# The first head group's output projection by seven products, and the first stage's angles and split moved

## The chip, the core and the metric

The kernel runs on one core of a Trainium2 chip. The metric is the device time of one execution in microseconds; a lower one is better. The engines are named as in the profile: PE (TensorE's matmuls) and PEld (its weight loads), DVE (VectorE), ACT (ScalarE), POOL (GpSimd) and SP (SyncE, which issues most DMAs).

## What is computed

Two blocks of a model follow each other on a sequence of 512 positions of width 1024. The change lies in the first one, which has two layers. Cut to what matters here:

```python
for l in range(2):
    h = x @ w_in[l]                                   # 1024 -> 6048 columns
    hg_q, hg_f, hg_i, hg_gate, ..., mem_q, mem_gate = split(h)
    y_hg  = hgrn2(hg_q, hg_f, hg_i, lower_bounds[l])   # 8 heads of 128, gated recurrence
    y_mla = latent_attention(...)                      # uses cos, sin of the positions
    y_mem = memory_attention(mem_q, mem, w_mem_k[l], w_mem_v[l])
    y = concat([y_hg * silu(hg_gate), y_mla * silu(..), y_mem * silu(mem_gate)])
    y = y @ w_out[l]                                   # 2048 -> 1024
    x = layernorm(2 ** 0.5 * x + y) * ln_g[l] + ln_b[l]
# the second block follows: two gated feed-forwards, neighbourhood attention, pooling
```

`hgrn2` uses f = lb + (1 - lb) sigmoid(z), the keys (1 - lb) sigmoid(-z), the values hg_i, and a state that is carried over chunks of the sequence.

## The kernel before

Everything is in 32-bit floats. A product of two matrices is made of three matmuls per tile, on a high part of each operand (rounded to the matmul's float type) and a low part (the rest): high x high, low x high, high x low. Weights come as units of up to four tiles of 128x512. SP loads a unit into one of two buffers `raw`, ACT casts its tiles into `wh` (line 1428), POOL makes `wl` = `raw` - `wh` (line 999), and PE takes the tiles from a ring of three units. ACT prepares a unit two ahead of the one that PE works on. SP loads a buffer anew when the lows of its last user are done.

All engines walk the same list `plan`, built from line 540 on. Its entries are a `Block` (one matrix product, whose pieces are the banks of PSUM of each unit), a `Seven` (below), and a `Phase` (anything else), whose slots hold pieces of blocks that PE runs between the phase's own matmuls. Every engine issues its instructions in the order of the list; semaphores that count steps and bank readings hold them together. A block names who reads its banks out of PSUM (`evac`, `engine`).

The first block's layer starts with the recurrence's heads in two groups of four (`for g in range(2)`, line 575). For each group the list has: the gate product ("forget", read by ACT as two sigmoids into `FG` and `K`, lines 1453 and 1454), the phase `forget` (DVE scales `FG` and `K` of each head by the lower bounds, lines 2196 and 2197), the values' product (copied by DVE into `V`, line 1912), nine `level` phases, and four phases that turn keys, update states, read out and normalize. A `level` is 128 small matmuls on PE into banks 4 to 7 (line 1267), which DVE reads in two halves and then multiplies `Q`, `K` and `FG` by each other (lines 2249 to 2251); the next level on PE waits for that, half by half. Between the levels PE runs pieces of other products, two per level: in the first group the values, the output gate and the next queries; in the second group the output gate, the output projection of the first group (`out_blocks(l, 0)`, two blocks of 512 columns, read by DVE into `xs` as alpha * xs + bank, line 1918) and the latent product. After each group the phase `transpose` turns the gated output `G` into `yh` (ACT, line 1532) and `yl` (DVE, line 2095), the operand of the output projection.

`Seven` is a product by Strassen's scheme in seven products instead of eight, used so far in the feed-forwards of the second block:

```python
SEVEN = (("a11", "b11", (0, 0)), ("a12", "b21", (0, 0)), ("s2", "t2", (0, 1)), ("s1", "t1", (1, 1)),
         ("s3", "t3", (1, 1)), ("s4", "b22", (0, 1)), ("a22", "t4", (1, 0)))
```

Each row has a half of the activations (256 positions by half of the depth), a half of the weights, and the quarter of the result into which the sum so far is read. The s are sums of halves that DVE makes and splits into high and low parts (`split_first`, `split_second`, lines 1812 to 1823); the t are four weight sums that DVE makes (`weight_sums`, line 1891; the plan entry `Sums` places them). The 14 banks of such a block have keys 0 to 13, two per row of the table. They lie in banks 4 to 7 of PSUM, and the products run on within a bank: a row's matmuls on a bank wait until DVE has read the row before on the same bank (line 1877).

The first stage, ahead of the layers, makes the memory's keys and values of both layers (`w_mk`, `w_mv`). In it stand the phases `setup` (the lower bounds), `angles` (the positions' angles on DVE, sine and cosine on ACT, lines 2037 to 2061 and 1506, 1507), `split_x` (the two halves of x into high and low parts, line 1519 on ACT, 2078 on DVE) and `rope_table` (four transposes of the table of cosines, line 1159, copied by ACT).

Of the kernel before, what the change touches and what calls it, by code (L numbers as in the profile page):

```python
# [38 lines left out]
P = 128  # L39
SEQ = 512  # L40
D = 1024
# [25 lines left out]
class Block:  # L67
# [3 lines left out]
    def __init__(self, w, ktiles, width, kind, operand, evac, engine, arg=None, banks=4, late=False):  # L71
# [6 lines left out]
        self.by_columns = False  # L78
# [92 lines left out]
class Phase:  # L171
# [4 lines left out]
    def __init__(self, kind, pe=0, act=0, dve=0, slots=1, writes=None, free_running=False, src=None, tiles=0,  # L176
# [6 lines left out]
        self.together = False  # L183
# [191 lines left out]
def build(nc, x, x_t, mem_t, positions, w_in, w_uq, w_uk, w_uv, w_mk, w_mv, w_out, ln_g, ln_b, cols_in,  # L375
# [3 lines left out]
    with ctx:  # L379
# [76 lines left out]
        rope_nat = area(B * 2, T, 128)  # L456
# [99 lines left out]
        for l in range(DEPTH):  # L556
# [9 lines left out]
            mem_queries = blk(MEM_Q_OFF, 512, "tr", "scaled", "act", (q_mem, -MEM_SCALE), late=True)  # L566
            for g in range(2):
                add(blk(HG_OFF[1] + 512 * g, 512, "tr", "forget", "act", None))
                add(Phase("forget", dve=1, layer=l, group=g))
# [5 lines left out]
                else:  # L575
                    add(values)
# [20 lines left out]
                transpose(G, 4, "y", col("hg_gain", l))  # L597

# [46 lines left out]

        def ffn(wg, wu, wd, gains, by_columns=False):
# [5 lines left out]
            sevens_of = [Seven(w_cols(wd, c, width // P, 0, D), width // P, i == 0) for i, (c, width) in enumerate(chunks[:-1])]  # L652
            for i, (c, width) in enumerate(chunks):
# [4 lines left out]
                elif i:  # L658
                    add(Part(sevens_of[i - 1], 0, 1, 2) if i == last else sevens_of[i - 1])
                add(Block(w_cols(wu, 0, KD, c, width), KD, width, "tr", "x", "times_gate", "dve", i == last,  # L660
                          banks=width // P))
                if i == last:
# [4 lines left out]
                if i == 1:  # L667
                    sevens_of[0].turn_over = True
# [215 lines left out]
        def weight_half(b, name):  # L884
# [4 lines left out]
                    "b22": second[:, h:2 * h, :], "t1": sums[:, 0, 0:h, :], "t2": sums[:, 1, 0:h, :],  # L889
                    "t4": sums[:, 2, 0:h, :]}[name]  # L890
# [112 lines left out]
        def _(pe):  # L1003
# [55 lines left out]
            def seven_piece(pc):  # L1059
# [3 lines left out]
                s = key // 2  # L1063
                if p == 0:
# [25 lines left out]
            for e in plan:  # L1090
# [13 lines left out]
                if e.kind == "level" and e.level == 0:  # L1104
# [3 lines left out]
                    wait(pe, act_evac, e.evac_before[0])  # L1108
# [1412 lines left out]
```

## Time and profile before

| | us |
|---|---|
| median of 3 runs | 2090.19 (2088.51 to 2090.87) |
| the profiled execution | 2089.43 |
| its span, first to last instruction | 2087.6 |
| PE busy | 2060.0 |
| POOL busy | 949.1 |
| DVE busy | 1055.5 |
| ACT busy | 819.0 |

The profile is of one execution. A matmul's record runs from its start to its modelled end, and matmuls overlap, so the spacing of two starts is what one costs. Idle time of an engine is named with what ended it, in brackets behind a row of the timeline.

### The profile page before, as it was taken

Reading aid. Unit: us, or ns where it says so; the run is one execution under the profiler, and the core shown is the slowest. Engines: PE = TensorE matmul, PEld = TensorE weight load, DVE = VectorE, ACT = ScalarE, POOL = GpSimd, SP = SyncE. Lnnn points to the kernel's source line nnn. Section 1 sums busy time; section 2 is a strip of 40 time slices with the busy share of each in tenths; the row PEclk is TensorE's granted clock in tenths of the full one; section 3 lists DMA queues with packets and bytes.
Section 4 is the critical chain, followed back from the end, with each engine's and each line's share of the span. In section 5 each row is a group of like instructions: output and inputs, shape, how many; then the busy total and the mean of one; then the engine's idle time right before and its main releaser. Section 6 shows DMA issues by size and latency. Waiting matters only on the chain.

```text
span 2087.6 us, 33796 instructions
## 1 busy us (share of the span) xinstructions
PE 2060.0 (99%) x13712; PEld 1718.9 (82%) x13712; DVE 1055.5 (51%) x1861; ACT 819.0 (39%) x1665; POOL 949.1 (45%) x734
## 2 busy tenths in 40 slices
PE   7999999999999999999999999999999999999998
PEld 7878888778978888778888888888888898888886
DVE  6273465535564375634564554443432537534574
ACT  5423325554424234555523232344523433233245
POOL 4643433232443533222457656643445337676533
PEclk9999999999999999999999999999999999999999
DMA  6522223122321212213133333333132223333322
GB/s 237 178 82 81 78 69 100 43 76 66 101 83 62 98 59 71 62 61 111 55 111 120 100 100 101 112 118 100 61 104 99 81 81 120 103 121 101 101 71 91
DMA packets 98684, 196.69 MB, mean 94 GB/s; under 512 B 3680, under 2 KB 12256, under 8 KB 98144
## 3 DMA queue, kind: packets, MB, share of 16 engines
q1 hardware_dynamic: 95072, 183.25, 26.9%
q10 hardware_dynamic: 3456, 11.27, 1.6%
q8 instruction: 109, 1.79, 0.3%
q14 instruction: 47, 0.39, 0.1%
HBM read 192.41 MB, written 2.10 MB: 93 GB/s over the span
## 4 chain that ended last, share of the span: by engine, by line
PE 58%; ACT 1%; DVE 1%; issue 0%; DVEq 0%
PE ps L1049 15%; PE ps L1051 15%; PE ps L1050 15%; PE ps L1077 3%; PE ps L1079 3%; PE ps L1078 3%; PE ps L1190 1%; PE ps L1330 1%; PE ps L1198 0%; PE ps L1207 0%; PE ps L1353 0%; PE ps L1373 0%; PE ps L1362 0%; PE ps L1243 0%; PE ps L1225 0%
## 5 line engine op out<-in xcount | busy, mean ns | idle before, releaser
L999 POOL TENSOR_TENSOR wl<-raw,wh 128x512 fp32r<-128x512 f32 (+2 forms) x676 | 877.5, 1324 | 1034.1 <-ACT wh L1428 1024.7
L1428 ACT CAST wh<-raw 128x512 fp32r<-128x512 f32 (+2 forms) x692 | 378.6, 604 | 615.2 <-PE ps L1051 440.4
L1049 PE MATMUL ps<-xh,wh 128*128 128x512 f32 (+1 forms) x1376 | 514.2, 374 | 1.7 <-issue 1.7
L1051 PE MATMUL ps<-xh,wl 128*128 128x512 f32 (+1 forms) x1376 | 508.8, 370 | 0.0
L1050 PE MATMUL ps<-xl,wh 128*128 128x512 f32 (+1 forms) x1376 | 508.5, 370 | 0.0
L1049 PEld LDWEIGHTS ps<-xh,wh 128*128 128x128 f32 x1376 | 259.3, 188 | 47.2 <-issue 4.5
L1051 PEld LDWEIGHTS ps<-xh,wl 128*128 128x128 f32 x1376 | 259.1, 188 | 44.3
L1050 PEld LDWEIGHTS ps<-xl,wh 128*128 128x128 f32 x1376 | 259.3, 188 | 42.3
L1049 PE MATMUL ps<-wh,xh 128*128 128x512 f32 (+1 forms) x608 | 238.9, 393 | 0.4 <-issue 0.4
L1050 PE MATMUL ps<-wl,xh 128*128 128x512 f32 (+1 forms) x608 | 234.4, 386 | 0.0
L1051 PE MATMUL ps<-wh,xl 128*128 128x512 f32 (+1 forms) x608 | 234.4, 385 | 0.0
L1877 DVE TENSOR_TENSOR side<-side,ps 128x512 f32<-128x512 f32 x124 | 84.2, 686 | 115.3 <-PE ps L1079 115.3
L1049 PEld LDWEIGHTS ps<-wh,xh 128*128 128x128 f32 x608 | 114.1, 188 | 22.8 <-issue 1.5
L1051 PEld LDWEIGHTS ps<-wh,xl 128*128 128x128 f32 x608 | 114.1, 188 | 21.7
L1050 PEld LDWEIGHTS ps<-wl,xh 128*128 128x128 f32 x608 | 114.2, 188 | 20.4 <-issue 0.2
L1049 PE MATMUL ps<-wh,yh 128*128 128x512 f32 x304 | 123.3, 406 | 2.2 <-POOL wl L999 2.0
L1051 PE MATMUL ps<-wh,yl 128*128 128x512 f32 x304 | 118.8, 391 | 0.0
L1050 PE MATMUL ps<-wl,yh 128*128 128x512 f32 x304 | 118.5, 390 | 0.0
L999 POOL TENSOR_TENSOR wl<-work,wh 128x512 fp32r<-128x512 f32 x54 | 71.9, 1352 | 79.8 <-ACT wh L1428 79.8
L1930 DVE TENSOR_TENSOR work<-ps,work 128x512 f32<-128x512 f32 x36 | 24.6, 689 | 160.3 <-PE ps L1051 160.3
L1428 ACT CAST wh<-work 128x512 fp32r<-128x512 f32 x54 | 32.0, 617 | 129.0 <-DVE work L1891 105.7
L1449 ACT ACTIVATE work<-ps 128x512 f32<-128x512 f32 x76 | 45.6, 600 | 73.9 <-PE ps L1051 73.8
(304 smaller groups left out, 2978.4 us busy)
## 6 DMA issues: line engine op xcount, KB each, us to landing
raw<-w_in SPq DMA_DIRECT2D x58, 1024.0 KB, 5.2
raw<-w_out SPq DMA_DIRECT2D x20, 1024.0 KB, 5.1
raw<-f1g SPq DMA_DIRECT2D x10, 1024.0 KB, 5.1
raw<-f1u SPq DMA_DIRECT2D x10, 1024.0 KB, 5.1
raw<-f1d SPq DMA_DIRECT2D x10, 1024.0 KB, 5.0
raw<-f2g SPq DMA_DIRECT2D x10, 1024.0 KB, 5.1
raw<-f2u SPq DMA_DIRECT2D x10, 1024.0 KB, 5.1
raw<-f2d SPq DMA_DIRECT2D x10, 1024.0 KB, 5.1
```

What stands on the lines that cost most here:

```text
L999: pool.tensor_tensor(wl[s], source(u, k), wh[s].bitcast(F32), ALU.subtract).then_inc(low_done, 1)
L1049: pe.matmul(o, still[0], move[0], start=k0 + k == 0, stop=False)
L1050: pe.matmul(o, still[0], move[1], start=False, stop=False)
L1051: mm = pe.matmul(o, still[1], move[0], start=False, stop=k0 + k == b.ktiles - 1)
L1077: pe.matmul(o, sh, mh, start=k == 0 and s in CHAIN_FIRST, stop=False, skip_group_check=True)
L1078: pe.matmul(o, sh, ml, start=False, stop=False, skip_group_check=True)
L1079: mm = pe.matmul(o, sl, mh, start=False, stop=k == h - 1, skip_group_check=True)
L1190: mm = pe.matmul(ps[:, 4 + h, 0:width], q_heads[:, 2 * p + h, cut], k_heads[:, p, h, 0:width], start=True, stop=True)
L1428: act.copy(wh[:, v % 3, k, 0:width], source(v, k)).then_inc(high_done, 1)
L1449: ins = act.activation(b.arg[:, j, :], src, ACT.Silu)
L1877: ins = dve.tensor_tensor(dst, dst, src, ALU.add)
L1930: dve.tensor_tensor(hidden[:, j, :], src, SG[:, j, :], ALU.mult).then_inc(dve_evac, 1)
```

## The change

The output projection of the first group becomes a `Seven` and runs as one block on PE, right behind the second group's gate product and ahead of the levels. The second group's values move from before the levels into their slots, where the output projection was. The four transposed tiles go to `v_n` as plain floats, DVE makes the halves and their parts from there, and the readings go into `xs`, with the factor alpha on the first reading of each quarter. The scalings of the phase `forget` of the second group stand between the readings of the block, one head ahead of keys 0, 2, 4 and 6. Level 0 waits for all bank readings on DVE.

In the first stage both halves of `split_x` move behind the second layer's memory keys, `angles` moves behind its memory values, and `rope_table` behind the first gate product.

The core of the diff:

```diff
@@ class Seven
-        self.half, self.turn_over = ktiles // 2, False
+        self.half, self.turn_over, self.rescale = ktiles // 2, False, False
+        self.turned, self.forget = None, None
...
@@ the first stage in the plan
             if l:
+                add(Phase("split_x", act=2, dve=2, free_running=True))
                 add(Phase("split_x", act=2, dve=2, first_head=2, writes="x", free_running=True))
...
-            if l == 0:
-                add(Phase("angles", act=2, dve=3))
-                add(Phase("split_x", act=2, dve=2, free_running=True))
-        add(Phase("rope_table", pe=1, act=1, free_running=True))
+        add(Phase("angles", act=2, dve=3))
...
@@ a layer in the plan
+            out_first = Seven(w_cols(w_out[l], 0, 4, 0, D), 4, True)
+            out_first.rescale = True
+            out_first.hidden, out_first.s3, out_first.t = v_n, area(0, 2, 256), (
+                V[:, 0:2, :], V[:, 2:4, :], area(512, 2, 512))
             for g in range(2):
-                add(blk(HG_OFF[1] + 512 * g, 512, "tr", "forget", "act", None))
-                add(Phase("forget", dve=1, layer=l, group=g))
+                forget_gate = blk(HG_OFF[1] + 512 * g, 512, "tr", "forget", "act", None)
+                add(forget_gate)
+                if l == 0 and g == 0:
+                    add(Phase("rope_table", pe=1, act=1, free_running=True))
+                if g:
+                    add(Sums(out_first))
+                forget = Phase("forget", dve=1, layer=l, group=g)
+                if g == 0:
+                    add(forget)
...
-                    add(values)
+                    out_first.forget, forget.inside, forget.block = forget, True, forget_gate
+                    add(out_first)
+                    add(forget)
...
-                    beside([gate] + out_blocks(l, 0) + [ahead], *((ph, 2) for ph in levels[:8]), (turn, 2),
-                           (states, 1), (read, 1), (gated, 4))
+                    values.over = True
+                    beside([values, gate, ahead], *((ph, 2) for ph in levels[:8]), (turn, 2), (states, 1), (read, 1),
+                           (gated, 4))
...
                 transpose(G, 4, "y", col("hg_gain", l))
+                if g == 0:
+                    plan[-1].seven, out_first.turned = out_first, plan[-1]
+                    plan[-1].counts = 4, 4, 0
...
@@ PE, a piece of a Seven, and level 0
+                if key == 0 and b.turned:
+                    pe.wait_ge(act_step, b.turned.act + 4)
...
                     wait(pe, act_evac, e.evac_before[0])
+                    wait(pe, dve_evac, e.evac_before[1])
...
@@ ACT, transpose
-                    dest = operand[e.dest][0]
+                    dest = e.seven.hidden if e.seven else operand[e.dest][0]
...
@@ DVE
-                dst, src = facc[:, p + 2 * row, n * 512:(n + 1) * 512], ps[:, b.bank(key), :]
-                if b.arg and (row, n) not in [x[2] for x in SEVEN[:s]]:
+                dst, src = (xs if b.rescale else facc)[:, p + 2 * row, n * 512:(n + 1) * 512], ps[:, b.bank(key), :]
+                if b.rescale and (row, n) not in [x[2] for x in SEVEN[:s]]:
+                    ins = dve.scalar_tensor_tensor(out=dst, in0=dst, scalar=ALPHA, in1=src, op0=ALU.mult, op1=ALU.add)
+                elif b.arg and (row, n) not in [x[2] for x in SEVEN[:s]]:
...
+            def forget_head(e, h):
+                if e.inside:
+                    dve.wait_ge(act_evac, e.block.evacs[h])
+                hh = 4 * e.group + h
+                lb, om = (lower[:, e.layer, i, hh:hh + 1] for i in (0, 1))
+                dve.tensor_scalar(FG[:, h, :], FG[:, h, :], om, lb, ALU.mult, ALU.add)
+                ins = dve.tensor_scalar(K[:, h, :], K[:, h, :], om, None, ALU.mult)
+                if h == 3:
+                    step_done(ins)
...
+                if isinstance(e, Seven) and e.forget:
+                    for pc in e.pieces():
+                        if pc[0].key(pc) in (0, 2, 4, 6):
+                            forget_head(e.forget, e.key(pc) // 2)
+                        read_bank(pc)
+                    continue
...
+                    if e.seven:
+                        dve.wait_ge(act_step, e.act + 4)
+                        split_first(e.seven)
+                        split_second(e.seven)
+                        continue
```

Where `split_first` and the others took a half's size they now take the block, which names its own areas; the feed-forwards' blocks get theirs by a function `activated`. Their instructions stay the same.

How the instructions stand. First ACT in the first stage, from the lower bounds' exponential on (`wh<-raw` are the casts of weights, four to a unit; `trig` the sine and cosine, `xh` the parts of x). Before:

```order
L1503 ACTIVATE stat<-stat 128x16
L1428 CAST wh<-raw 128x512 x8
L1506 ACT_TABLE_LOAD
L1506 ACTIVATE trig<-work 128x64
L1507 ACTIVATE trig<-work,cols 128x64
L1519 CAST xh<-work 128x1024 x2
L1428 CAST wh<-raw 128x512 x8
L1519 CAST xh<-work 128x1024 x2
```

After:

```order
L1531 ACTIVATE stat<-stat 128x16
L1456 CAST wh<-raw 128x512 x16
L1547 CAST xh<-work 128x1024 x4
L1456 CAST wh<-raw 128x512 x8
L1534 ACT_TABLE_LOAD
L1534 ACTIVATE trig<-work 128x64
L1535 ACTIVATE trig<-work,cols 128x64
```

The eight casts of the second layer's memory values now follow the eight before them directly, and the table load and the sines stand behind the first gate product's casts.

Second DVE in the second group, from the first group's transposes to level 0 (`work<-work,lower` are the scalings of the heads, `work<-ps` of line 1912 the values' copies, line 2220 the reading of level 0). Before:

```order
L2095 SCALAR_TENSOR_TENSOR yl<-ps,cols,yh 128x512 x4
L2196 TENSOR_SCALAR work<-work,lower 128x512
L2197 TENSOR_SCALAR work<-work,lower 128x512
L2196 TENSOR_SCALAR work<-work,lower 128x512
L2197 TENSOR_SCALAR work<-work,lower 128x512
L2196 TENSOR_SCALAR work<-work,lower 128x512
L2197 TENSOR_SCALAR work<-work,lower 128x512
L2196 TENSOR_SCALAR work<-work,lower 128x512
L2197 TENSOR_SCALAR work<-work,lower 128x512
L1912 COPY work<-ps 128x512 x4
L2220 TENSOR_TENSOR work<-ps,cols 128x512
```

After, from the weight sums (line 1922; the 18 operations on the halves stand ahead of them) to the eighth reading of the block:

```order
L1922 TENSOR_TENSOR work<-raw 128x1024
L1922 TENSOR_TENSOR raw<-raw 128x1024
L1922 TENSOR_TENSOR work<-raw,work 128x1024 x2
L2016 TENSOR_SCALAR work<-work,lower 128x512
L2017 TENSOR_SCALAR work<-work,lower 128x512
L1904 SCALAR_TENSOR_TENSOR xs<-xs,ps 128x512 x2
L2016 TENSOR_SCALAR work<-work,lower 128x512
L2017 TENSOR_SCALAR work<-work,lower 128x512
L1908 TENSOR_TENSOR xs<-xs,ps 128x512 x2
L2016 TENSOR_SCALAR work<-work,lower 128x512
L2017 TENSOR_SCALAR work<-work,lower 128x512
L1904 SCALAR_TENSOR_TENSOR xs<-xs,ps 128x512 x2
```

A head's two scalings now stand ahead of every second pair of the first readings.

Third PE at the start of the second group's level 0, with what its instructions wait for. Before, behind the values' last matmuls:

```order
L1049 MATMUL ps<-wh,xh 128x512
L1050 MATMUL ps<-wl,xh 128x512
L1051 MATMUL ps<-wh,xl 128x512
L1267 MATMUL ps<-work 32x64 [waits act_evac,dve_step,act_step]
L1267 MATMUL ps<-work 32x64 x63
```

After, behind the last bank of the seven products:

```order
L1104 MATMUL ps<-wh,yh 128x512 [waits dve_evac]
L1105 MATMUL ps<-wl,yh 128x512
L1106 MATMUL ps<-wh,yl 128x512
L1104 MATMUL ps<-wh,yh 128x512
L1105 MATMUL ps<-wl,yh 128x512
L1106 MATMUL ps<-wh,yl 128x512
L1295 MATMUL ps<-work 32x64 [waits act_evac,dve_evac,dve_step,act_step]
L1295 MATMUL ps<-work 32x64 x63
```

The level follows the seven products and waits for DVE's readings of banks, which it did not name before.

## Rows read from the trace of the kernel before

**Rows 1.** Page, part 1: busy us, share of the span, instructions of each engine.

```profile
PE 2060.0 (99%) x13712; PEld 1718.9 (82%) x13712; DVE 1055.5 (51%) x1861; ACT 819.0 (39%) x1665; POOL 949.1 (45%) x734
```

**Rows 2.** Timeline (start us, us, instruction, idle before): second group's values, PE and DVE.

```profile
217.13 0.39 PE L1049 MATMUL ps<-wh,xh 128*128 128x512 f32 x1
...
238.66 0.39 PE L1051 MATMUL ps<-wh,xl 128*128 128x512 f32 x1
238.98 0.43 PE L1267 MATMUL ps<-work 128*32 128x64 f32 x16
...
239.09 0.69 DVE L1912 COPY work<-ps 128x512 f32<-128x512 f32 x1 [2.03 <-PE ps L1051]
```

**Rows 3.** Stretches, one Strassen block: stretch, length, PE, PEld, DVE, ACT, POOL, clock, DMA.

```profile
1176.76:1195.80 19.04, 19.04 (x85) 15.77 (x84) 8.93 (x13) 8.18 (x15) 14.36 (x12) 1.00 0.22 63
```

**Rows 4.** Timeline, first stage: PE, ACT and DVE around 40 to 48 us.

```profile
47.58 0.47 PE L1049 MATMUL ps<-wh,yh 128*128 128x512 f32 x1 [1.96 <-POOL wl L999]
...
41.19 1.28 ACT L1506 ACT_TABLE_LOAD   x1 [4.22 <-DVE work L2051]
...
44.77 0.62 ACT L1428 CAST wh<-raw 128x512 fp32r<-128x512 f32 x1
...
40.86 0.22 DVE L2051 SCALAR_TENSOR_TENSOR work<-work 128x64 f32<-128x64 f32 x1
```

**Rows 5.** Timeline, ACT, SP and POOL around the first group's transposes.

```profile
195.83 2.42 ACT L1532 ACTIVATE yh<-ps,cols 128x512 fp32r<-128x512 f32 x4 [0.23 <-issue]
...
189.97 0.37 SPq L980 DMA_DIRECT2D raw<-w_in  x1
...
198.84 5.04 POOL L999 TENSOR_TENSOR wl<-raw,wh 128x512 fp32r<-128x512 f32 x4 [8.89 <-ACT wh L1428]
```

**Rows 6.** Timeline, DVE's halves and sums in a feed-forward, and POOL beside them.

```profile
1155.93 0.69 DVE L1823 TENSOR_TENSOR work<-work 128x512 f32<-128x512 f32 x1
...
1162.81 0.41 DVE L1812 CAST yh<-work 128x512 fp32r<-128x512 f32 x1
...
1166.83 1.21 DVE L1891 TENSOR_TENSOR work<-raw 128x1024 f32<-128x1024 f32 x1
...
1169.10 1.21 DVE L1891 TENSOR_TENSOR work<-raw,work 128x1024 f32<-128x1024 f32 x1
...
1155.95 6.38 POOL L999 TENSOR_TENSOR wl<-raw,wh 128x512 fp32r<-128x512 f32 x4 [4.84 <-ACT wh L1428]
```

**Rows 7.** Timeline, ACT at the second group's gate product.

```profile
209.23 1.28 ACT L1453 ACT_TABLE_LOAD   x1 [2.11 <-PE ps L1051]
210.53 0.60 ACT L1453 ACTIVATE work<-ps 128x512 f32<-128x512 f32 x1
```

**Rows 8.** Timeline, DVE's scalings of the second group's heads, and POOL beside them.

```profile
219.11 1.53 DVE L2197 TENSOR_SCALAR work<-work,lower 128x512 f32<-128x512 f32 x1
...
224.85 0.47 DVE L2197 TENSOR_SCALAR work<-work,lower 128x512 f32<-128x512 f32 x1
...
219.00 5.65 POOL L999 TENSOR_TENSOR wl<-raw,wh 128x512 fp32r<-128x512 f32 x4 [1.43 <-ACT wh L1428]
```

**Rows 9.** Timeline, DVE's readings of a Strassen block's 14 banks, and POOL.

```profile
1124.71 9.33 DVE L1877 TENSOR_TENSOR side<-side,ps 128x512 f32<-128x512 f32 x14 [10.40 <-PE ps L1079]
...
1130.03 10.06 POOL L999 TENSOR_TENSOR wl<-raw,wh 128x512 fp32r<-128x512 f32 x8 [1.21 <-ACT wh L1428]
```

**Rows 10.** Timeline, first group's fourth level: PE, DVE and POOL.

```profile
127.11 0.74 PE L1267 MATMUL ps<-work 128*32 128x16 f32 x64
129.12 0.74 PE L1267 MATMUL ps<-work 128*32 128x16 f32 x64 [1.28 <-DVE work L2251]
...
121.78 1.72 DVE L2249 TENSOR_TENSOR work<-work 128x512 f32<-128x512 f32 x1
...
128.46 0.61 DVE L2251 TENSOR_TENSOR work<-work 128x256 f32<-128x256 f32 x1
...
118.33 6.31 POOL L999 TENSOR_TENSOR wl<-raw,wh 128x512 fp32r<-128x512 f32 x4 [8.08 <-ACT wh L1428]
```

More of the change, by code:

```diff
@@ L182, in __init__ @@
         self.slots = [[] for _ in range(slots)]
-        self.together = False
+        self.together = self.inside = False
+        self.seven = None
 class Load:
@@ L644, in load_gains, with activated @@
             add(Load(*pairs))
+        def activated(w, ktiles, first):
+            b = Seven(w, ktiles, first)
+            b.hidden, b.s3, b.t = hidden, hidden_s3, [sums[:, i] for i in range(3)]
+            return b
         def ffn(wg, wu, wd, gains, by_columns=False):
@@ L661, in ffn @@
                           banks=width // P))
+                plan[-1].splits_for = sevens_of[i] if i < last else None
                 if i == last:
@@ L888, in weight_half @@
             return {"b11": first[:, 0:h, :], "b21": first[:, h:2 * h, :], "b12": second[:, 0:h, :], "t3": second[:, 0:h, :],
[L889 to L890 removed]
+                    "b22": second[:, h:2 * h, :], "t1": b.t[0][:, 0:h, :], "t2": b.t[1][:, 0:h, :],
+                    "t4": b.t[2][:, 0:h, :]}[name]
         def source(u, k):
@@ L1799, in after, with hidden_half @@
                 dve.wait_ge(dve_chain, n)
-            def hidden_half(name, h):
+            def hidden_half(b, name):
+                h = b.half
                 if name == "s3":
-                    return hidden_s3[:, 0:h, :]
+                    return b.s3[:, 0:h, :]
                 row, col_ = {"a11": (0, 0), "a12": (0, 1), "a21": (1, 0), "a22": (1, 1), "s1": (1, 0), "s2": (0, 0),
                              "s4": (0, 1)}[name]
-                return hidden[:, col_ * h:(col_ + 1) * h, 256 * row:256 * row + 256]
@@ L1809, in half_high, with half_low @@
-            def half_high(name, h):
+                return b.hidden[:, col_ * h:(col_ + 1) * h, 256 * row:256 * row + 256]
+            def half_high(b, name):
                 s = [x[0] for x in SEVEN].index(name)
-                return noted(dve.tensor_copy(half_parts(s, h)[0], hidden_half(name, h)))
-            def half_low(name, h):
+                return noted(dve.tensor_copy(half_parts(s, b.half)[0], hidden_half(b, name)))
+            def half_low(b, name):
                 s = [x[0] for x in SEVEN].index(name)
-                high_part, low_part = half_parts(s, h)
-                dve.tensor_tensor(low_part, hidden_half(name, h), high_part.bitcast(F32), ALU.subtract).then_inc(
+                high_part, low_part = half_parts(s, b.half)
+                dve.tensor_tensor(low_part, hidden_half(b, name), high_part.bitcast(F32), ALU.subtract).then_inc(
@@ L1837, in split_first, with split_a11, split_s3 @@
+            def split_a11(b):
+                after(half_high(b, "a11"))
+                half_low(b, "a11")
+            def split_s3(b):
+                after(combined(b, "s3", "a11", "a21", ALU.subtract))
+                after(half_high(b, "s3"))
+                half_low(b, "s3")
+            def split_first(b):
+                a11 = half_high(b, "a11")
+                s3 = combined(b, "s3", "a11", "a21", ALU.subtract)
                 after(a11)
-                half_low("a11", h)
+                half_low(b, "a11")
@@ L2009, in _ @@
                     weight_sums(e.block)
+                    continue
+                if e.inside:
                     continue
@@ L2193, in _ @@
                     for h in range(4):
-                        hh = 4 * e.group + h
-                        lb, om = (lower[:, e.layer, i, hh:hh + 1] for i in (0, 1))
-                        dve.tensor_scalar(FG[:, h, :], FG[:, h, :], om, lb, ALU.mult, ALU.add)
-                        ins = dve.tensor_scalar(K[:, h, :], K[:, h, :], om, None, ALU.mult)
-                    step_done(ins)
+                        forget_head(e, h)
                 elif e.kind == "level" and e.level == 0:
```

67 lines of the change are left out of this document (30 added, 37 removed).

## Prediction

> **What bounds the kernel now.** I read the page's first part first: TensorE (PE) has a matmul in flight for 2060.0 of 2087.6 us [rows 1]. So a removed matmul is worth its spacing, and a new wait of PE is worth its whole length; the other engines cost nothing until PE waits for them. A plain 128x512 matmul takes its place on PE every 0.2266 us: the second group's values start at 217.13 and their 96th matmul starts at 238.66, 21.53 / 95 [rows 2]. The Strassen matmuls of the feed-forward cost the same: 84 of them from 1176.76 until the next block, 19.04 us [rows 3]. The timeline of the first 60 us has one long hole, 1.96 us before 47.58 [rows 4]. The other engines are read at the places where the change puts work: VectorE (DVE) and GpSimd (POOL) around the second group.
>
> **The change part by part.**
>
> *Matmuls.* Per layer the first group's output projection is 2 blocks x 4 k-tiles x 4 banks x 3 = 96 matmuls; by Strassen's scheme it is 7 products x 2 banks x 2 k-tiles x 3 = 84. Two layers: 24 x 0.2266 = **-5.44 us**. Every one of them lies on PE's path, so nothing of this is hidden.
>
> *First stage.* PE's hole at 47.58 was released by POOL's low part, that one waited for ScalarE's (ACT) cast at 44.77, and ACT had stood still 4.22 us for DVE's small angle operations, then loaded its sine table and split half of x [rows 4]. The change lets ACT make those casts directly behind the previous ones, and takes angles and both splits later. The hole should go: **-2.0 us**. What is late next is x's split, which the first gate block needs when PE ends the memory values, about 2 us earlier than now. If it holds PE there, up to 2.0 us comes back, so this term lies between -2.0 and 0; I take the end -2.0, since ACT has nothing to wait for between its casts and the split. The angles stand behind the memory values, with a gate block of about 22 us ahead of the table's transposes as cover.
>
> *Halves and sums.* DVE now makes 18 operations on the halves after the transposes and 4 weight sums, before the Strassen block. I use the before's clock. ACT's four copies of the transposed tiles end at 195.83 + 2.42 = 198.25, and POOL has four lows from 198.84 [rows 5]. In the feed-forward the same operations show both speeds [rows 6]: with POOL at its four lows (6.38 us), DVE made one operation free and four slow ones from 1155.93 to 1162.81; the eight behind them took 4.02 us (1162.81 to 1166.83), and a sum takes 1.135 us (1166.83 to 1169.10 for two). So here five operations, the last of them slow, run until POOL is done at about 205.5, the remaining thirteen take about 5.9 us, to 211.4, and three sums end at 211.4 + 3.4 = 214.8. The second weight load was issued at 189.97 [rows 5], so it is no limit. ACT waits with its next cast for these three sums, and with it the gate's activations that stand behind it in its queue. From 214.8: cast 0.6, table load 1.28, two activations of 0.6 [rows 7], cast, and a POOL low of about 1.3 end near 220, while PE needs that tile at 217.13 + 24 x 0.2266 = 222.6. Cover 2.6 us; priced at nothing.
>
> *Forget heads between the evacuations.* This is the term that I trust least. DVE makes two scalings per head ahead of pairs of bank readings. PE may begin the products on a bank only after the bank's last reading: key 8 (a bank of the block's pieces, 1.36 us each) needs key 4's, key 10 needs key 6's. A reading from PSUM costs 0.67 us even under POOL: 14 in 9.33 us [rows 9]. A scaling costs 0.46 us alone, but while POOL runs it takes 1.44 us: four of them from 219.11 to 224.85 [rows 8]. POOL has 10 lows of the block and then those of the values, so it is busy throughout. Key 1's matmuls end at about 220.0 (217.13 + 12 x 0.2266, and 0.16 for the last one's tail), so it is read by 220.75; then come three heads and five readings until key 6: 220.75 + 5 x 0.67 + 3f, with f the price of a head. PE wants key 10 at 217.13 + 60 x 0.2266 = 230.75. So PE waits 3f - 6.65. Alone f is 0.92 and the wait is nothing; with both scalings slow f is 2.88 and it is 2.0 us. The first scaling of a head falls somewhere within a low and waits for a part of it, so I take f = 2.65: **+1.3 us per layer**, between 0 and 2.0.
>
> *Level 0 behind the block.* Level 0 uses the same four banks, so PE must wait until DVE has read the last one; nothing stands between them on PE. Now the level follows at once: 238.66 to 238.98, 0.32 us. With the wait: the matmul's 0.39, DVE's start 0.04 behind it and 0.69 for a reading [rows 2], about 0.05 back, so 1.17 - 0.32 = **+0.85 us per layer**. A DVE that is behind at key 13 would add to it.
>
> *Values in the levels.* The values now fill levels 0 to 3, as in the first group. There PE waits 1.28 us inside the fourth level: POOL's four lows from 118.33 make DVE's two multiplications slow, and the last one of that pair ends at 128.46 + 0.61 = 129.07, while PE's first half of the level ended at 127.11 + 0.74 = 127.85 [rows 10]. In the second group the lows come about 2.5 us later against the levels, one operation more is slow, and one copy of a values bank fewer stands before PE's release. The before has no such hole in its second group. I take **+1.2 us per layer**, between 0 and 2.0.
>
> *The rest.* Eight readings into xs with the factor alpha become 14 (in the block), and the lows and casts grow by six tiles per layer, on POOL and ACT, which are 45% and 39% busy [rows 1]; their price is in the three terms above. The rope table's transposes and copies only change place. SP's loads keep their order; the two behind the block wait for the sums as well, with two units of cover.
>
> **Sum.** -5.44 - 2.0 + 2 x (1.3 + 0.85 + 1.2) = -5.44 - 2.0 + 6.7 = **-0.75 us**. The profiled execution took 2089.43, 0.76 under the median of 2090.19, so the median goes to 2089.4.
>
> **A rule against it.** DVE's scalings stretch from 0.46 to 1.44 us beside POOL's lows, and readings from PSUM don't [rows 8, 9]. The Trainium skill, SBUF — State Buffer, section Who interferes with whom, says that a DVE instruction in a two-port mode or with two SBUF inputs and a GpSimd instruction take one pair of ports by turns, the later one blocked until the first has finished. Taken at its word each scaling would wait for a whole low. The rows show less than that for a run of scalings; it is the second rival below.
>
> **The rivals.** The result is a small difference of gains and waits, so each rival is one of these terms at its end.
>
> *Everything is covered.* The heads wait little for POOL and level 3 is released in time: only level 0's wait is left. -5.44 - 2.0 + 1.7 = -5.7, 2084.5. For it: the feed-forward's blocks run at full pace with POOL busy 14 us of 19 [rows 3]. Against it: no head stands between their readings.
>
> *Each scaling waits for a whole low (slower).* A low alone is 1.26 (5.04 / 4 [rows 5]) and a scaling 0.47, so f is 2 x 1.73 = 3.46, PE waits 3 x 3.46 - 6.65 = 3.7 per layer, and the fourth level's wait goes to its end, 2.0: -5.44 - 2.0 + 2 x (3.7 + 0.85 + 2.0) = +5.7, 2095.9, slower. It decides from f of about 3.2. For it: heads and readings alternate, so that each head meets a fresh low. Against it: the four scalings in a row at 1.44 [rows 8].
>
> *The first stage gives nothing.* The hole goes to the first gate block, since DVE's split of x runs beside POOL's lows: +2.0 on the forecast, 2091.4. This is the case in which half of the change doesn't do what it says.
>
> **How the numbers follow.** Forecast 0.52, everything covered 0.25, whole lows 0.12, first stage idle 0.11. The change has to move the time by 0.2%, 4.2 us (about what a measurement of this kernel can tell from none), to show: below 2086.0 or above 2094.4. The forecast's own range is 2086 to 2093, with 0.03 of it below and 0.01 above. Faster 0.28, the same 0.59, slower 0.13. The range reaches to the first rival and most of the way to the second: 2084.2 to 2095.2.
>
> **What would show it.** In the profile after: 24 fewer 128x512 matmuls; PE without a hole before the memory values of the second layer; the first Strassen pair of each layer without a wait; a wait of PE of about 0.8 us before level 0 of the second group, in both layers; one of about 1.3 us between the eighth and the eleventh bank of the block, with DVE's scalings at 1.4 us beside POOL; and one of about 1.2 us within the fourth level. If the scalings stand at 0.5 us, the first rival holds. A hole at the second Strassen pair, waiting for a POOL low, would mean that the sums end later than 214.8 by more than the 2.6 us of cover; this I don't expect, and it would add its length twice. If PE waits for DVE's x split before the first gate, the first-stage term is wrong.

## The result and the profile after

The changed kernel takes 2096.14 us (median of 7 runs, 2095.26 to 2096.35) where the kernel before takes 2089.24 beside it: a ratio of 1.003, 95% interval 1.0021 to 1.0039. It is slower by 6.9 us; the forecast was 2089.4, "the same", with a range that ended at 2095.2.

The profiled execution has a span of 2094.3 us. The page's first part (busy us, share, instructions) shows 24 matmuls fewer than [rows 1] and 2.7 us less of a busy PE, in a span that is 6.7 us longer: PE stands still more.

```profile
PE 2057.3 (98%) x13688; PEld 1714.7 (82%) x13688; DVE 1100.2 (53%) x1909; ACT 824.4 (39%) x1677; POOL 971.1 (46%) x746
```

**First stage.** The stretch from 25 to 60 us (stretch, length, then PE, PEld, DVE, ACT, POOL busy, clock, DMA share, GB/s) has no room left for the hole of [rows 4]; no wait of PE is listed from 25 to 102 us.

```profile
25.00:60.00 35.00, 34.98 (x200) 30.59 (x199) 27.79 (x36) 19.10 (x33) 23.14 (x16) 1.00 0.66 224
```

From the first matmul to the first group's level 0 it is 97.86 us before (7.82 to 105.68) and 95.76 after (7.56 to 103.32): 2.10 us gained, and kept (the first experiment below).

**The Strassen block** (84 matmuls) runs from 214.74 to level 0's first matmul at 239.42, in the second layer from 697.75 to 722.48. The timeline of PE (start, duration, instruction, idle before and its releaser) has five waits in the first of these:

```profile
215.87 0.39 PE L1106 MATMUL ps<-wh,zl 128*128 128x512 f32 x1
...
221.43 0.47 PE L1104 MATMUL ps<-wh,zh 128*128 128x512 f32 x1 [1.09 <-issue]
...
224.64 0.47 PE L1104 MATMUL ps<-wh,yh 128*128 128x512 f32 x1 [0.23 <-issue]
...
228.75 0.47 PE L1104 MATMUL ps<-wh,yh 128*128 128x512 f32 x1 [1.11 <-issue]
...
232.86 0.47 PE L1104 MATMUL ps<-wh,yh 128*128 128x512 f32 x1 [1.11 <-issue]
...
239.42 1.99 PE L1295 MATMUL ps<-work 128*32 128x64 f32 x128 [0.87 <-DVE xs L1904]
```

The four marked "issue" stand ahead of keys 4, 6, 8 and 10, each of which needs DVE's reading of the key four before it. The profile names no releaser for them; DVE's timeline in the same stretch does it better. L2016 and L2017 are the two scalings of a head, L1904 and L1908 readings of banks.

```profile
215.90 0.55 DVE L2016 TENSOR_SCALAR work<-work,lower 128x512 f32<-128x512 f32 x1 [1.83 <-ACT work L1482]
216.37 0.48 DVE L2017 TENSOR_SCALAR work<-work,lower 128x512 f32<-128x512 f32 x1
220.64 1.28 DVE L1904 SCALAR_TENSOR_TENSOR xs<-xs,ps 128x512 f32<-128x512 f32 x2 [3.79 <-PE ps L1106]
221.84 0.66 DVE L2016 TENSOR_SCALAR work<-work,lower 128x512 f32<-128x512 f32 x1
222.43 1.52 DVE L2017 TENSOR_SCALAR work<-work,lower 128x512 f32<-128x512 f32 x1
223.86 1.27 DVE L1908 TENSOR_TENSOR xs<-xs,ps 128x512 f32<-128x512 f32 x2
225.06 1.56 DVE L2016 TENSOR_SCALAR work<-work,lower 128x512 f32<-128x512 f32 x1
226.54 1.51 DVE L2017 TENSOR_SCALAR work<-work,lower 128x512 f32<-128x512 f32 x1
227.97 1.27 DVE L1904 SCALAR_TENSOR_TENSOR xs<-xs,ps 128x512 f32<-128x512 f32 x2
229.17 1.56 DVE L2016 TENSOR_SCALAR work<-work,lower 128x512 f32<-128x512 f32 x1
230.66 1.51 DVE L2017 TENSOR_SCALAR work<-work,lower 128x512 f32<-128x512 f32 x1
232.09 1.27 DVE L1904 SCALAR_TENSOR_TENSOR xs<-xs,ps 128x512 f32<-128x512 f32 x2
...
226.30 2.89 POOL L1023 TENSOR_TENSOR wl<-work,wh 128x512 fp32r<-128x512 f32 x2
229.16 5.39 POOL L1023 TENSOR_TENSOR wl<-raw,wh 128x512 fp32r<-128x512 f32 x4
```

Two things hold DVE up. The scalings cost about 1.5 us each beside POOL's lows, as feared; the three heads between readings take 2.02 (221.84 to 223.86), 2.91 and 2.92 us. And DVE stands still 3.79 us before its *first* reading, with PE named as the releaser. That name can't be right: key 0's last matmul is the one at 215.87 and was over at 216.26, 4.4 us before the reading. The reading waits for several semaphores, and ACT's timeline (L1481 and L1482 are the forget gate's two activations of a bank) suggests what came last:

```profile
212.85 0.62 ACT L1456 CAST wh<-work 128x512 fp32r<-128x512 f32 x1 [14.92 <-DVE work L1922]
213.49 1.28 ACT L1481 ACT_TABLE_LOAD   x1
214.78 0.60 ACT L1481 ACTIVATE work<-ps 128x512 f32<-128x512 f32 x1
...
219.21 0.65 ACT L1481 ACTIVATE work<-ps 128x512 f32<-128x512 f32 x1
219.70 0.65 ACT L1482 ACTIVATE work<-ps 128x512 f32<-128x512 f32 x1
```

ACT begins the forget gate's activations only behind the cast of the third sum, at 212.85, and alternates two activations with one cast; the last bank is done at 219.70 + 0.65 = 220.35. DVE's first reading of a block goes through `settle_before`, which asks for *all* evacuations (readings of banks) of the blocks ahead, the forget gate's four among them. So key 0 is read 0.3 us behind ACT's last activation; the experiments below test this.

**The fourth level** now waits as the first group's does in [rows 10]: 1.40 us, behind two multiplications of 1.78 and 1.59 us beside four lows in a row. Rows of PE, DVE, POOL and ACT:

```profile
262.97 0.74 PE L1295 MATMUL ps<-work 128*32 128x16 f32 x64 [1.40 <-DVE work L2307]
...
256.55 1.78 DVE L2306 TENSOR_TENSOR work<-work 128x512 f32<-128x512 f32 x1
258.37 1.59 DVE L2307 TENSOR_TENSOR work<-work 128x256 f32<-128x256 f32 x1
...
262.30 0.61 DVE L2307 TENSOR_TENSOR work<-work 128x256 f32<-128x256 f32 x1
262.82 0.68 DVE L1946 COPY work<-ps 128x512 f32<-128x512 f32 x1
...
254.78 6.33 POOL L1023 TENSOR_TENSOR wl<-raw,wh 128x512 fp32r<-128x512 f32 x4 [6.18 <-ACT wh L1456]
...
254.09 1.14 ACT L1456 CAST wh<-raw 128x512 fp32r<-128x512 f32 x2 [12.25 <-PE ps L1075]
```

### The profile page after: what moved, and what is told of

It reads as the page before. It is cut to its first block, busy times and chain, and to the rows that moved or that the text cites. A ratio compares the mean times of both kernels' runs of the same rounds, so it can differ in the third digit from the quotient of the medians.

```text
span 2094.3 us, 33849 instructions
## 1 busy us (share of the span) xinstructions
PE 2057.3 (98%) x13688; PEld 1714.7 (82%) x13688; DVE 1100.2 (53%) x1909; ACT 824.4 (39%) x1677; POOL 971.1 (46%) x746
## 4 chain that ended last, share of the span: by engine, by line
PE 57%; ACT 1%; DVE 1%; DMA 0%; issue 0%; DVEq 0%; ACTq 0%
PE ps L1073 15%; PE ps L1075 15%; PE ps L1074 15%; PE ps L1106 3%; PE ps L1104 3%; PE ps L1105 3%; PE ps L1218 1%; PE ps L1358 1%; PE ps L1226 0%; PE ps L1235 0%; PE ps L1381 0%; PE ps L1401 0%; PE ps L1390 0%; PE ps L1271 0%; PE ps L1253 0%
## 5 line engine op out<-in xcount | busy, mean ns | idle before, releaser
L1908 DVE TENSOR_TENSOR side<-side,ps 128x512 f32<-128x512 f32 x124 | 84.2, 686 | 115.4 <-PE ps L1106 115.4
L1023 POOL TENSOR_TENSOR wl<-work,wh 128x512 fp32r<-128x512 f32 x66 | 89.1, 1368 | 103.6 <-ACT wh L1456 103.6
L1456 ACT CAST wh<-work 128x512 fp32r<-128x512 f32 x66 | 39.5, 624 | 159.9 <-DVE work L1922 136.0
L1073 PE MATMUL ps<-wh,yh 128*128 128x512 f32 x240 | 97.3, 405 | 0.5 <-ACT work L1479 0.5
L1075 PE MATMUL ps<-wh,yl 128*128 128x512 f32 x240 | 93.8, 391 | 0.0
L1074 PE MATMUL ps<-wl,yh 128*128 128x512 f32 x240 | 93.5, 390 | 0.0
```

Source lines behind the costliest of these rows:

```text
L1023: pool.tensor_tensor(wl[s], source(u, k), wh[s].bitcast(F32), ALU.subtract).then_inc(low_done, 1)
L1073: pe.matmul(o, still[0], move[0], start=k0 + k == 0, stop=False)
L1074: pe.matmul(o, still[0], move[1], start=False, stop=False)
L1075: mm = pe.matmul(o, still[1], move[0], start=False, stop=k0 + k == b.ktiles - 1)
L1456: act.copy(wh[:, v % 3, k, 0:width], source(v, k)).then_inc(high_done, 1)
L1908: ins = dve.tensor_tensor(dst, dst, src, ALU.add)
```

## The experiments

The kernel before itself had medians between 2089.2 and 2090.8 beside these kernels, so small differences are read from the traces. For the block the comparison is its length, first matmul to level 0's first matmul, layer by layer.

### Half of the change: the first stage alone

```
-        rope_nat = area(B * 2, T, 128)
+        rope_nat = area(B * 6, T, 128)
...
 if l:
+    add(Phase("split_x", act=2, dve=2, free_running=True))
     add(Phase("split_x", act=2, dve=2, first_head=2, writes="x", free_running=True))
...
-            if l == 0:
-                add(Phase("angles", act=2, dve=3))
-                add(Phase("split_x", act=2, dve=2, free_running=True))
-        add(Phase("rope_table", pe=1, act=1, free_running=True))
+        add(Phase("angles", act=2, dve=3))
...
                 add(blk(HG_OFF[1] + 512 * g, 512, "tr", "forget", "act", None))
+                if l == 0 and g == 0:
+                    add(Phase("rope_table", pe=1, act=1, free_running=True))
```

> The kernel before with the first-stage part of the change alone (both splits of x behind the second layer's memory keys, angles behind its values, the rope table behind the first gate product); the second group is as before. Theory: the changed kernel's levels begin 2.1 us earlier against its first matmul than before's, and nothing takes that back, so this kernel takes 2089.24 - 2.1 = 2087.1 us. Rival: the hole moves to a place behind the first group, and the time stays at 2089.2.

2087.76 us, ratio 0.9989 (0.9981 to 0.9998): by the medians 1.4 us less than the kernel before beside it (2089.17). In the trace the first matmul stands 95.76 us before level 0, as in the changed kernel, 2.10 less than before. The first stage is a gain of its own, so the other part of the change costs more than the whole: about 8.4 us.

### What holds the block: two suspects, apart and together

First the wait goes: DVE's first reading of the block no longer asks for the forget gate's four evacuations.

```
-        def settle_before(eng, e):
+        def settle_before(eng, e, but=0):
...
-            wait(eng, act_evac, e.evac_before[0])
+            wait(eng, act_evac, e.evac_before[0] - but)
...
-                    settle_before(dve, b)
+                    settle_before(dve, b, 4 if b.kind == "seven" and b.rescale else 0)
```

> The changed kernel, but VectorE's first reading of the Strassen block waits for the evacuations up to the forget gate's own four, no longer for those four as well (each scaling of a head still waits for its own). Theory (late first reading): that wait holds VectorE 3.8 us, so that its readings run some 3.6 us late, and TensorE's four waits in the block, 4.18 us a layer, shrink to what the scalings alone cost, about 1.5 us: 2096.1 - 2 x 2.7 = 2090.8 us. Rival (scalings alone): VectorE has to do the same work between the readings, so the waits move but their sum stays: 2096 us.

2090.65 us, 5.5 less than the changed kernel. Key 1 is now read by 217.86 + 0.69 = 218.55, and in the first layer one wait of PE is left, ahead of key 10:

```profile
217.86 0.69 DVE L1904 SCALAR_TENSOR_TENSOR xs<-xs,ps 128x512 f32<-128x512 f32 x1 [0.19 <-PE ps L1106]
...
230.23 0.47 PE L1104 MATMUL ps<-wh,yh 128*128 128x512 f32 x1 [1.11 <-issue]
```

Then, with the wait in place, the kernel leaves out the scalings (a tiny operation keeps the count of steps):

```
+                if e.inside:
+                    if h == 3:
+                        step_done(dve.tensor_scalar(FG[:, 0, 0:1], FG[:, 0, 0:1], om, lb, ALU.mult, ALU.add))
+                    return
```

> The changed kernel without the second group's eight scalings of forget values and keys per layer (left out, so that the levels work on unscaled values); the wait of the first reading stays. Theory (late first reading): TensorE's first wait in the block, 1.25 us a layer, stays, the three behind it, 2.93 us, go: 2096.1 - 5.9 = 2090.3 us. Rival (scalings alone): all four go, 2096.1 - 8.4 = 2087.8 us.

2090.34 us. With the scalings gone the profile itself names, in the first layer, the releaser of the first reading, and it is ACT's last activation; PE's one wait left in the block is ahead of key 4:

```profile
220.46 1.28 DVE L1904 SCALAR_TENSOR_TENSOR xs<-xs,ps 128x512 f32<-128x512 f32 x2 [6.66 <-ACT work L1482]
...
221.25 0.47 PE L1104 MATMUL ps<-wh,zh 128*128 128x512 f32 x1 [1.21 <-issue]
```

Last, both edits:

> Both edits: no scalings in the second group (left out), and the first reading doesn't wait for the forget gate's evacuations. Either theory: TensorE has no wait inside the block, only the ones before level 0 (about 1.0 us) and in the fourth level (1.5 us) are left: 2096.1 - 8.4 = 2087.8 us. Above 2089 there would be a third cause, as the supply of weights.

2088.13 us. The block's stretches (columns as above) in the first layer: the changed kernel, then without the wait, without the scalings, without both.

```profile
214.74:239.42 24.68, 20.28 (x86) 15.30 (x85) 17.56 (x22) 13.06 (x26) 20.98 (x17) 1.00 0.39 127
```

```profile
214.94:236.79 21.85, 19.73 (x85) 15.45 (x84) 18.31 (x22) 13.10 (x26) 20.24 (x16) 1.00 0.34 108
```

```profile
214.44:236.01 21.57, 19.49 (x86) 15.53 (x84) 9.54 (x15) 13.10 (x26) 19.73 (x17) 1.00 0.38 117
```

```profile
215.05:235.12 20.07, 19.20 (x85) 15.61 (x84) 9.82 (x15) 13.08 (x26) 18.25 (x16) 1.00 0.33 107
```

24.68, 21.85, 21.57 and 20.07 us; the last is 84 x 0.2266 and level 0's wait. The scalings alone cost 1.78 us a layer, the wait alone 1.50, both 4.61: more than the sum. PE needs a reading only four keys later, and this lead absorbs a part of either delay, but only once: alone, each leaves the one wait shown above, together they make four. All three times lie within 0.4 us of what the late first reading predicted; "scalings alone" falls with the first two.

### Scalings that read PSUM

The forget gate's sigmoid stays in its bank (which nothing else uses during the block), and DVE makes both values from there.

```
+                    forget_gate.in_place = True
...
+                elif b.evac == "forget" and b.in_place:
+                    ins = act.activation(src, src, ACT.Sigmoid)
...
+                if e.inside:
+                    src = ps[:, e.block.bank(h), :]
+                    dve.tensor_scalar(FG[:, h, :], src, om, lb, ALU.mult, ALU.add)
+                    ins = dve.tensor_scalar(K[:, h, :], src, lower[:, e.layer, 2, hh:hh + 1], om, ALU.mult, ALU.add)
...
```

The edit of the first reading's wait stands beside this one. The third entry of `lower` is -om.

> The changed kernel without the first reading's wait for the forget gate's evacuations, and with the second group's sigmoid left in PSUM (one ScalarE activation in place), from where VectorE makes forget values and keys (g om + lb, and om - g om); the scalings thus read PSUM, no longer SBUF. Theory (GpSimd's lows stretch SBUF scalings, readings from PSUM keep 0.67 us): a head costs about 1.35 us for the 3.0 of before, TensorE's waits left in the block (0.3 + 1.3 us per layer) go: 2090.65 - 3.1 = 2087.5 us. Rival (the scalings are slow for another reason than their source): they stay at 1.5 us each and the time stays at 2090.6.

2086.98 us; the block is 20.07 us in both layers. The scalings, DVE's timeline:

```profile
218.59 0.81 DVE L2021 TENSOR_SCALAR work<-ps,lower 128x512 f32<-128x512 f32 x1
219.31 0.80 DVE L2022 TENSOR_SCALAR work<-ps,lower 128x512 f32<-128x512 f32 x1
```

0.8 us where they took 1.5, with POOL busy 19.32 of the block's 20.07 us; the head ahead of key 0, whose first scaling begins at 215.74 while POOL stands still (215.56 to 216.31), takes no less, 0.81. The forget value's arithmetic is the same in both kernels, so it is the source, not the arithmetic, that decides whether POOL's lows stretch a scaling.

### The gate ahead of the values in the second group's levels

```
-                    beside([values, gate, ahead], *((ph, 2) for ph in levels[:8]), (turn, 2), (states, 1), (read, 1),
+                    beside([gate, values, ahead], *((ph, 2) for ph in levels[:8]), (turn, 2), (states, 1), (read, 1),
                            (gated, 4))
```

> The changed kernel with the gate ahead of the values in the second group's levels, as the first 16 fills of before were gate and output projection. Theory: the wait in the fourth level (1.57 and 1.51 us) needs the copies of the values' banks on VectorE beside a unit's four lows; with the gate, whose banks ScalarE reads, it goes: 2096.1 - 3.1 = 2093.0 us. Rival: four lows of any unit at that place make it, and the time stays at 2096.1, or the wait moves to the level behind.

2093.39 us, 2.75 less than the changed kernel: the number came, but the reason was another. The copy of a values bank (262.82 in the rows above) stands *behind* the multiplication that releases PE. What differs are the lows (POOL, DVE, ACT):

```profile
255.29 1.29 POOL L1023 TENSOR_TENSOR wl<-raw,wh 128x512 fp32r<-128x512 f32 x1 [6.21 <-ACT wh L1456]
261.28 1.28 POOL L1023 TENSOR_TENSOR wl<-raw,wh 128x512 fp32r<-128x512 f32 x1 [4.70 <-ACT wh L1456]
...
257.05 0.68 DVE L2306 TENSOR_TENSOR work<-work 128x512 f32<-128x512 f32 x1
257.76 0.62 DVE L2307 TENSOR_TENSOR work<-work 128x256 f32<-128x256 f32 x1
...
254.59 0.62 ACT L1456 CAST wh<-raw 128x512 fp32r<-128x512 f32 x1 [12.22 <-PE ps L1075]
258.80 1.28 ACT L1477 ACT_TABLE_LOAD   x1 [3.59 <-PE ps L1075]
```

The gate's banks are read by ACT, in turn with its casts; so ACT waits for a bank behind each cast, the lows come one by one, and the two multiplications that took 1.78 and 1.59 us take 0.68 and 0.62. Values are read by DVE; ACT then casts a unit in one go, and POOL makes four lows in 6.33 us. The kernel before had the gate at that place of its second group, and no such wait there (its fourth level, from 260.41, runs through).

### A piece ahead of level 0, and the edits together

```
+                    add(Phase("between"))
+                    plan[-1].slots[0] = values.pieces()[:1]
...
-                    beside([values, gate, ahead], *((ph, 2) for ph in levels[:8]), (turn, 2), (states, 1), (read, 1),
-                           (gated, 4))
+                    beside([gate, ahead], *((ph, 2) for ph in levels[:8]), (turn, 2), (states, 1), (read, 1),
+                           (gated, 3), first_pieces=values.pieces()[1:])
```

> The changed kernel with one piece of values (12 matmuls, 2.72 us, on a bank of the other four) between the Strassen block and level 0 of the second group. Theory: TensorE's 1.03 us ahead of level 0 is the reading of the last bank and is hidden by these matmuls: 2096.1 - 2.1 = 2094.0 us. Rival: the piece's weights or its bank come no earlier than level 0 did, and the wait stands before the piece: 2096.1 us.

2097.56 us, 1.4 more than the changed kernel: neither of the two. Level 0's wait is gone, but the piece was missing at the end of the group, where four fills cover the last norm; the transposes behind it now wait 1.81 us where the changed kernel lists no wait at that place:

```profile
326.60 1.94 PE L1169 MATMUL ps<-ident,work 128*128 128x128 f32 x16 [1.81 <-DVE work L2339]
```

With the three other edits beside it (the first reading's wait, the scalings from PSUM, the gate ahead; the piece is then one of the gate):

```
+                    second_between.slots[0] = gate.pieces()[:1]
+                    beside([values, ahead], *((ph, 2) for ph in levels[:8]), (turn, 2), (states, 1), (read, 1),
+                           (gated, 3), first_pieces=gate.pieces()[1:])
```

> All of it together: no wait of the first reading, scalings from PSUM, the gate ahead of the values, and the gate's first piece between the block and level 0. Theory (the waits are separate terms): 2096.1 - 8.4 (block) - 2.1 (level 0) - 3.1 (fourth level) = 2082.6 us, faster than before and than the first stage alone. Rival: with the block at full pace the lows of the fills stand elsewhere against the levels, and the fourth level's 1.5 us per layer stays: 2085.7 us.

2086.76 us, nearer to the rival but not by its way alone: the block is free and level 0 no longer waits, but PE waits 1.8 us a layer behind the norm, as above, and 0.7 us in the fourth level, where the fills now stand one piece earlier.

Without the piece, that is with the three edits whose diffs stand above:

> The changed kernel with three edits: no wait of the first reading, scalings from PSUM, the gate ahead of the values; nothing between the block and level 0. Theory (the block's waits and the fourth level's are separate terms): 2086.98 - (2096.14 - 2093.39) = 2084.2 us. Rival: with the block at full pace the lows of the fills stand elsewhere against the levels, and the fourth level's wait comes back as in the kernel with all four edits (0.83 us a layer): 2085.9 us.

2084.39 us, ratio 0.9976 (0.9967 to 0.9985), as expected. And with a piece taken from level 0's own fills:

```
+                    second_between.slots[0] = gate.pieces()[:1]
+                    beside([values, ahead], (levels[0], 1), *((ph, 2) for ph in levels[1:8]), (turn, 2), (states, 1),
+                           (read, 1), (gated, 4), first_pieces=gate.pieces()[1:])
```

> The same, and the gate's first piece between the block and level 0, taken from level 0's own two fills, so that every later fill keeps its place and four are left beside the last norm. Theory: the loss of the two kernels with a piece between them was the cover behind the last norm (TensorE waited 1.97 us ahead of the transposes, 0.23 without the piece); with that cover kept the 1.03 us a layer ahead of level 0 are saved: 2.1 us less than the kernel without the piece, 2082.1 us. Rival: level 0 with one fill leaves VectorE's first multiplications uncovered, and TensorE waits there instead: no gain, 2084.2 us.

2084.04 us: the rival. PE no longer waits ahead of level 0, but a little later in the levels, for one of DVE's first multiplications:

```profile
243.02 0.74 PE L1299 MATMUL ps<-work 128*32 128x16 f32 x64 [0.48 <-DVE work L2308]
```

From the block's first matmul to the fourth level it is 41.22 us (215.09 to 256.31) where the kernel without the piece has 41.54 (215.15 to 256.69): of level 0's 1.03 us only 0.3 are saved, in the second layer 0.2.

### The same rule in the first group

Here the gate goes ahead of the values in the first group as well (the piece between its blocks is then the gate's), beside the three edits.

```
-                    plan[-1].slots[0] = values.pieces()[:1]
+                    first_between = plan[-1]
...
-                    beside([gate, ahead], *((ph, 2) for ph in levels[:8]), (turn, 2), (states, 1), (read, 1), (gated, 3),
-                           first_pieces=values.pieces()[1:])
+                    first_between.slots[0] = gate.pieces()[:1]
+                    beside([values, ahead], *((ph, 2) for ph in levels[:8]), (turn, 2), (states, 1), (read, 1), (gated, 3),
+                           first_pieces=gate.pieces()[1:])
```

> The kernel with three edits (no wait of the first reading, scalings from PSUM, the gate ahead of the values in the second group), and in the first group too the gate ahead of the values. Theory: the fourth level's wait needs the copies of the values' banks on VectorE beside a unit's four lows, in either group; the first group's 1.46 us a layer, which stood in the kernel before as well, goes too: 2084.4 - 2.9 = 2081.5 us. Rival: the first group has one fill fewer in front of its last norm and its lows stand one fill later, so the wait moves to another level: 2084.4 us.

2083.32 us, ratio 0.9964 (0.9952 to 0.9977): the fastest kernel of this study. The gain was 1.1 us for the 2.9 expected: PE's wait went from the 1.28 us of [rows 10] to 0.7, since the lows now come one by one, but those below each still stretch a multiplication (POOL, DVE):

```profile
116.22 1.67 POOL L1025 TENSOR_TENSOR wl<-raw,wh 128x512 fp32r<-128x512 f32 x1 [8.06 <-ACT wh L1458]
120.73 1.38 POOL L1025 TENSOR_TENSOR wl<-raw,wh 128x512 fp32r<-128x512 f32 x1 [2.84 <-ACT wh L1458]
123.56 1.55 POOL L1025 TENSOR_TENSOR wl<-raw,wh 128x512 fp32r<-128x512 f32 x1 [1.46 <-ACT wh L1458]
...
116.78 1.66 DVE L2319 TENSOR_TENSOR work<-work 128x512 f32<-128x512 f32 x1
...
120.98 1.60 DVE L2319 TENSOR_TENSOR work<-work 128x256 f32<-128x256 f32 x1
...
123.87 1.78 DVE L2318 TENSOR_TENSOR work<-work 128x512 f32<-128x512 f32 x1
```

The same diff on the kernel with the first stage's change alone, without Strassen's scheme:

> The kernel before with the first-stage part of the change and the first group's gate ahead of its values; the first group's output projection stays a plain product among the second group's fills. Theory, by the same rule: 2087.8 - 2.9 = 2084.9 us, so that Strassen's scheme with its waits mended is worth 3.4 us against it. Rival: the wait moves: 2087.8 us.

2086.33 us, ratio 0.9982 (0.9973 to 0.9991). So the scheme with its waits mended is worth 3.0 us (2083.32 against 2086.33), of the 5.44 us of its matmuls; level 0's wait (0.94 us a layer) is most of the rest.

## Why the prediction was wrong, point by point

- **Matmuls, -5.44.** Right: 24 fewer, the block runs at 0.2266 us per matmul where nothing holds it.
- **First stage, -2.0.** Right, -2.10 in the trace, and alone as well (there the medians fell by 1.4). "Gives nothing" falls.
- **Halves and sums, at nothing.** Right for PE: no wait at keys 1 to 3. Three sums were forecast for 214.8 on the clock on which the gate's product ends at 217.13; it ends 2.39 us earlier now, so 212.4; ACT's cast behind the third stands at 212.85. One figure on the way was off, the thirteen operations in 5.9 us (at the pace of eight in 4.02 they take 6.5); the cover of 2.6 us would have borne it.
- **Heads between the readings, +1.3 forecast, +4.61 and +4.66 measured** (24.68 and 24.73 against 20.07). Here it failed. The step that failed is "so it is read by 220.75", which took the end of key 1's matmuls as the only thing its reading waits for. On the new clock that is 218.36; key 1 was read at 220.64 + 1.28 = 221.92, 3.56 us later, because DVE's first reading also waits for ACT's last activation of the forget gate. With that wait taken out, key 1 is read when the forecast said (218.55 in a run whose block begins 0.20 us later). The same text had ACT's activations wait for the third sum, but asked only who on PE's way stands behind them, not which other engine waits for the last of the four. A smaller miss is the price of a head, 2.65. The mean of the three in the changed kernel, 2.62, agrees by luck: the first scaling of the first of them met only the end of a low (0.66 us at 221.84). Without the wait they take 2.71, 2.98 and 2.92 us (from 218.46, 222.36 and 226.54), and the forecast's formula 3f - 6.65 gives 1.96 beside 1.78 measured.
- **Level 0, +0.85.** Right in kind and nearly in size: 1.26 us from the last matmul to level 0's first, 0.32 before: +0.94.
- **Values in the levels, +1.2.** Right in kind: 1.40 us, behind multiplications made slow by four lows in a row, as it said. What it did not ask is why the four come in a row; with the gate ahead they don't, and the wait is gone.
- **The sum.** -5.44 - 2.1 + 2 x (4.64 + 0.94 + 1.4) = +6.4 against +6.9 measured; the 0.5 us between them are not placed. The block's excess over its forecast, 2 x (4.64 - 1.3) = 6.7, is the whole distance from 2089.4; 2 x 2.8 of it is the missed wait (24.68 - 21.85), 2 x 0.5 the dearer heads (1.78 - 1.3).
- **The rivals.** "Each scaling waits for a whole low" gave 2095.9, near the time, but by another way: it needed a head at 3.46 us, and the dearest took 2.92 (3.00 without the wait, in the second layer). The Trainium skill's SBUF — State Buffer, section Who interferes with whom, has one of the two engines blocked until the other's instruction is over. The rows agree with the turns: between 225.06 and 232.09 DVE's scalings come every 1.5 us, at the pace of POOL's lows (1.29 to 1.47 each). They don't agree with the price worked out from it: a turn took 1.5 us, not the 1.26 + 0.47 = 1.73 of the two alone.

What stays open: whether an order of ACT's instructions that puts all four activations ahead of the sums' casts would free the first reading too (not tried), and whether level 0's 1.03 us (1.26 less one matmul's 0.23) can be covered without opening another wait.

## What to carry to other kernels

When a step moves in front of work of another engine, list every semaphore that its *first* instruction waits for, and give each its own time in the new place; a catch-all wait ("everything ahead is settled") costs nothing where there is slack and becomes the bound where two steps are drawn together. Where the profile names a releaser that was long done, look for the last event that ended just before, on the other engines. And read which engine empties the banks of a fill: it decides whether the preparation of the next weights comes in one burst or drop by drop.

## What the hardware showed

- A VectorE scaling of 128x512 takes about 1.5 us SBUF to SBUF beside GpSimd's subtractions (0.48 at 216.37, begun just ahead of one, with the same operands) and 0.80 from PSUM with GpSimd at work throughout.
- Behind each of PE's four pauses in the block, the second matmul starts 0.30 to 0.31 us after the first (232.86 to 233.17), where 0.23 is the spacing elsewhere, at a granted clock of 1.00 throughout.
